# Expert gates of the first token block: one rounded 256-column product a token in place of two passes of 128 columns, built by VectorE and ScalarE together

## The edit

The gates of a token are rounded to fp32r (`gateT_hi`) and the rest is kept (`gateT_lo`). VectorE makes the one-hots of both keys for four tokens in one comparison. ScalarE scales the first key's one-hot twice for each token, once by the rest and once, in place, by the rounded gate. TensorE multiplies the second key's one-hot with the two side by side, in one rounded matmul of 256 columns a token, and VectorE adds the two halves as it takes them out of PSUM. A turn has four tokens instead of eight; there are 32 turns, after four of every five parts of down weights from step 20 on. The one-hots lie in an arena of their own, so that the gates can be brought back earlier: for the first pair of steps both halves are asked for before the first up weights.

```diff
-OB = 8
-TT = 8
+OB = 4
 KEPT = 3
 AHEAD = 4
 TURN_AFTER = 18
 SPREAD_FROM = 20
-SPREAD_LEAD = 0
+SPREAD_LEAD = 4
+TURNS = P // OT
+GROUP_TURNS = 16 // OT
...
+def spread_turn(j, u):
+
+    at = (j - SPREAD_FROM) * PARTS + u
+    turn = at - at // 5
+    return turn if at >= 0 and at % 5 < 4 and turn < TURNS else None
...
+        gateT_hi = sb("gateT_hi", [P, P], F32R)
...
+            with ExitStack() as onehot_only:
+                onehot = onehot_only.enter_context(nc.sbuf_tensor("onehot", [P, OB, OT, 3, NKEY], F32R))
...
-        onehot = peer_arena[:, 0:8192].rearrange("p (s k t n) -> p s k t n", k=2, s=OB, t=OT)
         score = peer_arena[:, 4096:8192].rearrange("p (b h n) -> p b h n", b=NB, h=PH)
-        gates_in = peer_arena[:, 4096:8192].rearrange("p (s b n) -> p s b n", s=2, b=NB)
+        gates_in = [peer_arena[:, at:at + 2048].rearrange("p (s n) -> p s n", s=2) for at in (0, 6144)]
...
-        selT = late[:, 896:1280].rearrange("p (k t) -> p k t", k=3)
+        selT = late[:, 896:1152].rearrange("p (k t) -> p k t", k=2)
+        gateT_lo = late[:, 1152:1280]
...
+            for j in range(AHEAD):
+                acts_back(j)
+            sp.wait_ge(gates_added, 16 * PK * PH)
+            second_gates_back(0)
             for u in range(2):
                 sp.wait_ge(gates_stored[u], 16 * (P // 32))
-            for j in range(AHEAD):
-                acts_back(j)
+            first_gates_back(0)
             weights(NTH["ex", 0])
-            sp.wait_ge(gates_added, 16 * PK * PH)
-            for turn in range(2):
-                gates_back(turn)
+            second_gates_back(1)
+            first_gates_back(1)
...
-                for q in (2 * turn, 2 * turn + 1):
-                    pe.wait_ge(S["onehot_ready"], q + 1)
-                    for t in range(OT):
-                        at = (4 + 2 * (turn % 2)) * 512 + (q % 2 * OT + t) * NKEY
-                        mm = pe.matmul(psf[:, at:at + NKEY], onehot[:, q % OB, 1, t, :], onehot[:, q % OB, 0, t, :],
-                                       start=True, stop=True)
-                    mm.then_inc(S["onehot_used"], 1)
+                pe.wait_ge(S["onehot_ready"], turn + 1)
+                for t in range(OT):
+                    at = (4 + 2 * (turn % 2)) * 512 + t * 2 * NKEY
+                    token = onehot[:, turn % OB, t]
+                    mm = pe.matmul(psf[:, at:at + 2 * NKEY], token[:, 2, :], token[:, 0:2, :].rearrange("p k n -> p (k n)"),
+                                   start=True, stop=True)
+                mm.then_inc(S["onehot_used"], 1)
...
-            def take_spread(turn):
-
-                group, e = turn // 2, turn % 2
-                u = group % 2
-                if turn == 0:
-                    act.wait_ge(gates_zeroed, 16 * FILLS)
-                if e == 0 and group >= 2:
-                    act.wait_ge(gates_stored[u], 16 * (group // 2))
-                act.wait_ge(S["onehot_used"], 2 * turn + 2)
-                at = (4 + 2 * e) * 512
-                act.copy(spread[u][:, :, e * TT:(e + 1) * TT],
-                         psf[:, at:at + TT * NKEY].rearrange("p (t n) -> p n t", n=NKEY)).then_inc(S["spread_out"], 1)
+            def weigh_onehots(q):
+
+                act.wait_ge(S["onehot_equal"], q + 1)
+                for t in range(OT):
+                    token, at = onehot[:, q % OB, t], q * OT + t
+                    act.activation(token[:, 1, :], token[:, 0, :].bitcast(F32), ACT.Copy, scale=gateT_lo[:, at:at + 1])
+                    ins = act.activation(token[:, 0, :], token[:, 0, :].bitcast(F32), ACT.Copy,
+                                         scale=gateT_hi[:, at:at + 1].bitcast(F32))
+                ins.then_inc(S["onehot_ready"], 1)
...
+                    if j == SPREAD_FROM - 1:
+                        weigh_onehots(u)
+                    turn = spread_turn(j, u)
+                    if turn is not None:
+                        if turn + SPREAD_LEAD < TURNS:
+                            weigh_onehots(turn + SPREAD_LEAD)
+                        if turn % GROUP_TURNS == 1 and turn > 1:
+                            store_spread(turn // GROUP_TURNS - 1)
+                        if turn == TURNS - 1:
+                            store_spread(turn // GROUP_TURNS)
...
-            own(dve.tensor_copy(selT.rearrange("p k t -> p (k t)"), ps[:, 4, 0:3 * P]))
-
-            for q in range(P // OT):
-                if q % 2 == 0:
+            dve.tensor_copy(selT.rearrange("p k t -> p (k t)"), ps[:, 4, 0:2 * P])
+            own(dve.tensor_copy(gateT_hi[:, :], ps[:, 4, 2 * P:3 * P]))
+            own(dve.tensor_tensor(gateT_lo, ps[:, 4, 2 * P:3 * P], gateT_hi[:, :], ALU.subtract))
+
+            def equal_onehots(q):
+
+                tokens = slice(q * OT, (q + 1) * OT)
+                numbers = con("iota").unsqueeze(1).unsqueeze(1).to_broadcast([P, OT, 2, NKEY])
+                wanted = selT[:, :, tokens].rearrange("p k t -> p t k").unsqueeze(3).to_broadcast([P, OT, 2, NKEY])
+                dve.tensor_tensor(onehot[:, q % OB, :, 0::2, :], numbers, wanted, ALU.is_equal).then_inc(S["onehot_equal"], 1)
+
+            def take_spread(turn):
+
+                group, e = turn // GROUP_TURNS, turn % GROUP_TURNS
+                u = group % 2
+                if turn == 0:
+                    dve.wait_ge(gates_zeroed, 16 * FILLS)
+                if e == 0 and group >= 2:
+                    dve.wait_ge(gates_stored[u], 16 * (group // 2))
+                dve.wait_ge(S["onehot_used"], turn + 1)
+                at = (4 + 2 * (turn % 2)) * 512
+                dve.tensor_reduce(spread[u][:, :, e * OT:(e + 1) * OT],
+                                  psf[:, at:at + OT * 2 * NKEY].rearrange("p (t k n) -> p n t k", k=2, n=NKEY), AX.X, ALU.add)\
+                    .then_inc(S["spread_out"], 1)
+
+            for q in range(SPREAD_LEAD):
+                equal_onehots(q)
+                next_rest()
+            for turn in range(TURNS):
+                take_spread(turn)
+                if turn + SPREAD_LEAD < TURNS:
+                    equal_onehots(turn + SPREAD_LEAD)
+                next_rest()
+                if turn % 4 == 3:
+                    next_rest()
```

More of the change, by code:

```diff
@@ L376, in two_blocks @@
         sb_logw sb_w sb_y sb_y_out y_ready x1_ready sub_done sub_out
-        tr_hi a_hi_ready a_lo_ready score_max exp_done sel_ready sel_turned onehot_ready onehot_used spread_out weighed x2_ready
+        tr_hi a_hi_ready a_lo_ready score_max exp_done sel_ready sel_turned onehot_equal onehot_ready onehot_used spread_out weighed x2_ready
         zero_ready zrms zstd kv_ready kv_copied blk_ready hdn_raw_out hdn_turned hdn_out kcmp kvar kstd kcn_ready vcmp_out kct_copied
@@ L502, in _, with first_gates_back, second_gates_back @@
             sp.dma_start(keys.rearrange("p c n -> p (c n)"), a["keys"]).then_inc(ld_keys, 16)
-            def gates_back(turn):
-                sp.dma_start(gates_in[:, turn % 2, 0, :].rearrange("p (g n) -> p g n", g=P // 16),
+            def first_gates_back(turn):
+                sp.dma_start(gates_in[0][:, turn % 2, :].rearrange("p (g n) -> p g n", g=P // 16),
                              gates_first[:, :, turn * 2 * EF * 16:(turn + 1) * 2 * EF * 16].rearrange("g p n -> p g n"))\
                     .then_inc(gates_landed[turn % 2], 16)
+            def second_gates_back(turn):
                 rows = gates_second[turn * 2 * CHUNK * P:(turn + 1) * 2 * CHUNK * P, :]
-                sp.dma_start(gates_in[:, turn % 2, 1, :].rearrange("p (f t) -> p f t", t=P),
+                sp.dma_start(gates_in[1][:, turn % 2, :].rearrange("p (f t) -> p f t", t=P),
                              rows.rearrange("(f p t) one -> p f (t one)", p=P, t=P)).then_inc(gates_landed[turn % 2], 16)
@@ L535, in _ @@
                         sp.wait_ge(S["weighed"], j)
-                        gates_back(j // 2 + 1)
+                        first_gates_back(j // 2 + 1)
+                        second_gates_back(j // 2 + 1)
             first_late = NTH["win2", 0]
@@ L911, in _ @@
                     column_part(bank, u)
-                    turn = (j - SPREAD_FROM) * PARTS + u + SPREAD_LEAD
-                    if 0 <= turn < P // TT:
+                    turn = spread_turn(j, u)
+                    if turn is not None:
                         spread_products(turn)
-            pe.wait_ge(S["spread_out"], P // TT)
+            pe.wait_ge(S["spread_out"], TURNS)
             for j in range(STEPS):
@@ L1343, in store_acts @@
                 act.dma_start(acts_dram[j], acts_out[j % KEPT]).then_inc(acts_stored[j % KEPT], 16)
-            def take_spread(turn):
-                group, e = turn // 2, turn % 2
-                u = group % 2
-                if turn == 0:
-                    act.wait_ge(gates_zeroed, 16 * FILLS)
-                if e == 0 and group >= 2:
-                    act.wait_ge(gates_stored[u], 16 * (group // 2))
-                act.wait_ge(S["onehot_used"], 2 * turn + 2)
```

(18 more changed lines are left out.)

## What the kernel has to compute

```python
    top_s, top_i = lax.top_k(sub_scores, K)
    cand_s = top_s[:, :, 0, :, None] + top_s[:, :, 1, None, :]
    cand_id = top_i[:, :, 0, :, None] * N_KEYS + top_i[:, :, 1, None, :]
    best_s, best_c = lax.top_k(cand_s.reshape(T, PEER_HEADS, K * K), K)
    expert_id = jnp.take_along_axis(cand_id.reshape(T, PEER_HEADS, K * K), best_c, axis=-1)
    gate = jax.nn.softmax(best_s, axis=-1)
    ...
        u = expert_down[ib]
        a = jnp.einsum('pd,ped->pe', xb, u).astype(jnp.float32)
        act = jax.nn.gelu(a, approximate=False) * gb
        v = expert_up[ib]
        return jnp.einsum('pe,ped->pd', act.astype(xb.dtype), v)
```

## The kernel as it stood

| | |
|---|---|
| time, three runs, median (lowest to highest) | 1372.91 us (1364.04 to 1373.88) |
| profiled execution: time, span | 1368.99 us, 1367.0 us |
| TensorE matmuls busy | 1292.3 us (95%) |
| VectorE busy | 981.1 us (72%) |
| ScalarE busy | 673.4 us (49%) |
| GpSimd busy | 304.5 us (22%) |
| chain that ended last, by engine | PE 86%, DVE 7%, SPq 3%, ACT 2% |
| one-hot products (L902) in the trace | 256 matmul records, 497.0 to 568.6 us |
| first up product (L625) after the last down product | 659.3 us |

### Profiler output for the unedited kernel

The page is one execution under the profiler, slowest core; times in us unless marked ns, Lnnn a source line. Parts: engine busy times, 40 slices in busy tenths (PEclk is TensorE's granted clock), DMA queues, the critical chain, the costliest instruction groups (busy, mean ns, idle before and its releaser), DMA issues.

```text
span 1367.0 us, 20026 instructions
## 1 busy us (share of the span) xinstructions
PE 1292.3 (95%) x8046; PEld 1151.6 (84%) x8046; DVE 981.1 (72%) x1904; ACT 673.4 (49%) x890; POOL 304.5 (22%) x186
## 2 busy tenths in 40 slices
PE   3789988999999999999999999999989997899998
PEld 3567768999999999999888888888867786798997
DVE  6788877889999899744676677676666455655554
ACT  2564354455555645444544554545455554454443
POOL 0025100078876877550000000000000031000000
PEclk8898999999999999999999999999999999999999
DMA  9864648967777777878987879787653441355552
GB/s 367 317 231 176 226 153 288 313 210 245 219 228 232 232 215 241 305 237 315 332 292 266 305 274 308 277 307 273 221 208 129 152 170 62 124 185 185 188 189 86
DMA packets 138287, 317.12 MB, mean 232 GB/s; under 512 B 24783, under 2 KB 71120, under 8 KB 132306
## 3 DMA queue, kind: packets, MB, share of 16 engines
q1 hardware_dynamic: 101106, 265.42, 54.5%
q10 hardware_dynamic: 14016, 33.56, 6.6%
q0 software_dynamic: 23072, 16.86, 6.4%
HBM read 280.61 MB, written 35.20 MB: 231 GB/s over the span
## 4 chain that ended last, share of the span: by engine, by line
PE 86%; DVE 7%; SPq 3%; ACT 2%; issue 1%; DMA 1%; DVEq 0%; ACTq 0%
PE ps L614 12%; PE ps L613 12%; PE ps L615 11%; PE ps L625 11%; PE ps L627 11%; PE ps L626 11%; PE ps L591 2%; PE ps L902 2%; PE ps L592 2%; PE ps L593 2%; DVE w_lo L1627 2%; SPq L482 1%; PE ps L954 1%; DMA wring<-in_w_in 1%; PE ps L753 1%
## 5 line engine op out<-in xcount | busy, mean ns | idle before, releaser
L1627 DVE TENSOR_TENSOR w_lo<-wring,w_hi 128x1024 fp32r<-128x1024 f32 (+1 forms) x404 | 494.6, 1229 | 226.1 <-ACT w_hi L1165 222.3
L1165 ACT CAST w_hi<-wring 128x1024 fp32r<-128x1024 f32 (+1 forms) x404 | 419.9, 1045 | 329.3 <-PE ps L615 213.2
L613 PE MATMUL ps<-hT_hi,w_hi 128*128 128x256 f32 x1344 | 377.6, 281 | 0.0
L614 PE MATMUL ps<-hT_lo,w_hi 128*128 128x256 f32 x1344 | 376.7, 280 | 0.0
L615 PE MATMUL ps<-hT_hi,w_lo 128*128 128x256 f32 x1344 | 375.8, 280 | 0.0
L1579 POOL DMA_INDIRECT gates_of_second<-late x128 | 247.8, 1936 | 139.5 <-DMA gates_of_second<-zeros 59.4
L613 PEld LDWEIGHTS ps<-hT_hi,w_hi 128*128 128x128 f32 x1344 | 253.2, 188 | 0.7
L614 PEld LDWEIGHTS ps<-hT_lo,w_hi 128*128 128x128 f32 x1344 | 252.6, 188 | 0.3
L625 PE MATMUL ps<-w_hi,a_hi 128*128 128x512 f32 x640 | 252.3, 394 | 0.0
L615 PEld LDWEIGHTS ps<-hT_hi,w_lo 128*128 128x128 f32 x1344 | 252.0, 187 | 0.0
L627 PE MATMUL ps<-w_hi,a_lo 128*128 128x512 f32 x640 | 250.8, 392 | 0.0
(11 more groups left out here) (313 smaller groups left out, 1414.4 us busy)
## 6 DMA issues: line engine op xcount, KB each, us to landing
wring<-in_peer_down SPq DMA_DIRECT2D x32, 2048.0 KB, 7.8
wring<-in_peer_up SPq DMA_DIRECT2D x32, 2048.0 KB, 7.8
wring<-in_w_in SPq DMA_DIRECT2D x12, 2048.0 KB, 9.0
pages<-in_ada_t POOLq DMA_DIRECT2D x32, 512.0 KB, 5.1
acts_by_expert<-pages ACTq DMA_DIRECT2D x32, 512.0 KB, 3.3
peer_arena<-acts_by_expert SPq DMA_DIRECT2D x32, 512.0 KB, 8.7
wring<-in_w_up SPq DMA_DIRECT2D x8, 2048.0 KB, 8.8
wring<-in_w_down SPq DMA_DIRECT2D x8, 2048.0 KB, 7.9
```

Of the source, the lines that this page charges most:

```text
L613: pe.matmul(o, hi[:, k, :], hT_hi[:, k, :], start=(k == 0), stop=False)
L614: pe.matmul(o, hi[:, k, :], hT_lo[:, k, :], start=False, stop=False)
L1165: act.copy(split_part(kind, w_hi, u, width(kind, j)), part_of(kind, wring[:, n % RING, :], u, width(kind, j))).then_inc(split_hi, 1)
L1627: dve.tensor_tensor(lo, part_of(kind, wring[:, n % RING, :], u, width(kind, j)), hi, ALU.subtract)\
```

## Expected

TensorE alone was taken to bound the changed stretch, with VectorE and ScalarE keeping up. From 1372.9 us, 13.4 us saved on products, less about half a microsecond of waits, gave 1360 us, range 1352 to 1368 us.

## Measured

Change in run time: -1.1%.

The changed kernel takes 1356.67 us (median of 13 runs, 1353.07 to 1365.05) where the kernel before takes 1373.53 us in the same comparison. The ratio is 0.9894, 95% interval [0.9877, 0.9912]: about 14.6 us, 1.06%, less, with 12.1 to 16.9 us inside the interval; the two medians lie 16.9 us apart. The profiled execution took 1355.67 us with a span of 1353.9 us, against 1368.99 and 1367.0.

A forecast was written before the change was run, and what follows sets the result against it.

The forecast's parts named there:

- the whole gain on TensorE: Down-weights stretch: TensorE alone sets the end, so cutting its one-hot products from 28.5 to 15.1 us saves 13.4 us.
- the sum: Whole kernel: 1372.9 - 13.4 us, with about half a microsecond going to waits, predicted as 1360 us.
- The term for the products: TensorE's one-hot products: sixteen turns cost 28.5 us before; 128 rounded matmuls of 0.118 us cost 15.1 us after.
- the half microsecond of waits: Start of the changed stretch: about half a microsecond of the saving was expected to go to waits.
- The helpers: Per five parts of down weights: VectorE near 15 us, ScalarE 15 us with issues, both under TensorE's 16.0 us.
- The rival that made ScalarE the limit: Turns: 128-column activations cost 0.36 us, ScalarE needs 18.0 us per five parts, kernel ends near 1376 us; no separate chance.
- the passage to the up products: From down to up products: bringing gates back ahead of the first up weights brings nothing, since TensorE doesn't wait there.

## Review

### Why the prediction was right

- **What makes the kernel faster.** The prediction put the whole gain on TensorE, which alone ends this stretch: 28.5 us of one-hot products in f32 give way to 15.1 us of rounded ones. Right. Eight tokens took 1.78 us before and take 0.93 us now, 14.9 us for 128. With the new products issued twice, the kernel took 1372.13 us, ratio 1.0002 [0.9983, 1.0021] to the kernel before, and the stretch that holds the change, from the three transposes of the chosen gates to the first up product, went from 164.7 to 179.0 us. The time follows these matmuls one to one, and this is the main cause of the 14.6 us. The Trainium skill, page "FP8 and Floating Point Precision", section "TensorE Precision Notes", says that a true FP32 matmul takes four passes through the array. The traces agree nearly: 128 columns in f32 took 1.78 / 8 = 0.223 us, 256 rounded columns 0.118 us, so a column costs 3.8 times as much in f32.

- **The size.** Forecast: 1360 us, 12.9 us less. Measured: 1356.67 us, and 14.6 us less by the ratio. In the stretch that the sum is about, the saving was 176.6 - 164.7 = 11.9 us, 1.0 less than forecast. The nearness of the whole time is in part luck: a wait that was not forecast, told below, took about 2.6 us off the saving, and 2.7 us of the 14.6 lie outside the stretch or in the noise, where no run places them. Without that wait the stretch shortens by 176.6 - 162.1 = 14.5 us. The term for the products was slightly small. Eight tokens' turns were 4.61 us apart before only up to the twelfth; the last four distances were 4.72 to 4.81 us, about 0.7 us more in all, and why isn't shown. The new products took 14.9 instead of 15.1 us, and the half microsecond of waits that was put at the start of the stretch did not occur.

- **The helpers.** The prediction gave ScalarE 14.3 to 15 us and VectorE 14.7 to 15 us of work for each 16.0 us of TensorE, on the ground that a 128-column activation takes 0.26 us. VectorE was right (1.13 us an operation). The activation takes 0.295 us, so ScalarE needs 5 x 0.94 + 32 x 0.295 + 1.1 = 15.2 us, without issues and waits. It still fits: turns are 3.30 us apart in the changed kernel, just the sum of the matmuls. The room was thin. With a turn after every part, instead of after four of every five, the kernel took 1362.77 us, 4.8 us more in this stretch by the trace. There VectorE also waited 7.8 us for its result buffers, which took 8.6 to 10.1 us to be stored, TensorE waited 3.8 us, and its granted clock was 0.50 for 3 us after the longest of its waits. The rival that made ScalarE the limit, at 0.36 us an activation, did not come about.

- **The step that failed: the passage to the up products.** The prediction said that the new order of transfers brings nothing because TensorE doesn't wait there, and put half a microsecond of waits at the start of the stretch. The order did bring nothing: with that order alone given to the kernel before, it took 1371.27 us, ratio 1.001 [0.999, 1.0031]. But the stretch's start had no wait, and the passage got one of 2.7 us. What was overlooked is that 32 turns over 40 parts make the last one start at 619 us instead of 567: the last gates are in DRAM only at 631.7 us, 13.6 us before TensorE would be ready for the first up product (645.3 us, without its wait), which needs them back. With the first up weights issued ahead of them, at 625.4 instead of 632.1 us, nothing was won: TensorE then waited for the gates, which took 12.3 us to return, and the stretch stayed at 164.6 us. With the activations of two steps and a pair of gates put off as well, they took 9.8 us, the wait fell from 2.8 to 0.2 us, and the stretch to 162.1 us. So this wait is the late last store and a full transfer queue behind it, together. Whether the 2.6 us reach the end of the kernel isn't shown: this lighter kernel took 1357.54 us and the changed one beside it 1355.78, with intervals wider than that. That the missed wait hid in the result is luck: the saving on TensorE was itself larger than forecast, and the two offset each other.

- **How the queue holds weights back.** In the changed kernel the place for the first up weights was free before 625 us, and they were issued at 632.14 us, right behind a wait for a store that they don't need. The Trainium skill, page "DMA: Bandwidth & Descriptors", section "Anatomy of one DMA — SWDGE (gpsimd) path", says that a wait on a semaphore happens on the issuing sequencer, before dispatch. By that rule everything behind it in program order waits too, and the trace agrees: with the weights moved ahead of that wait, they were issued at 625.41 us. The same section's fit for DMAs issued by GpSimd, 2.0 us plus bytes over 436e3, would make about 4.4 us of a 1 MB store, an estimate. These stores are issued by ScalarE; in the changed kernel seven of the eight took 3.9 to 9.1 us, median 4.6, and the last, with the passage's transfers beside it, 10.6. So the fit is near where there is room and far too short where there isn't, and the measurement decides.

### What to carry to other kernels

If one engine ends a stretch without a gap, price its instructions as pitches between starts and count them: rounding the one-hot products, with the rest carried in a second half of the columns, saved what the pitches said, because the exact 0 and 1 side needs no second half. Work moved to the helpers is free only as a sum over a period, so add up pitches, not the durations that overlap, and look at the buffers and stores on their way too. And when a stretch gets thinner but longer, ask what stands at its end: here the last store was issued 47.5 us later (620.99 instead of 573.48 us), and the next stage needs what it stored. Moving another transfer ahead of it won nothing; asking for less behind it did.

### What the runs showed that I had not expected

- The store of one group of gates (1 MB) took 10.3 to 10.6 us where the passage's transfers ran beside it and as little as 3.9 us elsewhere in the changed kernel, and waits for such stores, up to 2.2 us a group, also fell on VectorE in the kernel with a turn after every part.
- A short stop of TensorE can cost more than itself. With a turn after every part it stood still for 1.9 us within 2.6, and the 16 matmuls recorded in the 3 us from 546.5 us ran at a granted clock of 0.50, where 28 fit into 3 us at 1.00. Two later waits, of about 1 us each, were followed by no such fall.
- The second block, which no kernel here changed, differs by itself. From the transposes at its start to the end it took 351.4 us in the changed kernel, 353.3 before, and 358.7 in the profiled execution with a turn after every part. In the first 58 us of it the mean granted clock was 0.94, 0.94 and 0.91 of full speed, and in the stretch of 60 us that begins about 118 us in it was 0.89, 0.89 and 0.84, so parts of these stretches ran below the upper level. Over the whole of this block TensorE was busy 331.6 us before, 330.1 in the changed kernel and 338.6 with a turn after every part, for the same 1947 matmuls, and the mean granted clock was 0.97, 0.97 and 0.95. So the lower clock accounts for the 7.3 us between the last two, and what lowered it isn't shown; it doesn't account for the 1.9 us between the first two. A comparison of single executions is therefore uncertain by several microseconds; the distances inside the changed stretch, where the granted clock was 1.00 before and after, repeated within 0.2 us.
